# A transformer layer on eight cores: half of the last weight chunks loaded from ACT's DMA queue

### What does this kernel compute?

```python
D_MODEL = 2048; SEQ = 256; D_FF = 5632
def reference(x, mem, ...):
    h = rmsnorm(x, attn_norm[l])
    proj = h @ w_in[l]
    ...
    x = x + jnp.concatenate([o_attn, o_rnn], axis=-1) @ w_out[l]
    x = x + memory_cross_attention(rmsnorm(x, xattn_norm[l]), mem, ...)
    g, u = jnp.split(rmsnorm(x, ffn_norm[l]) @ w_gate_up[l], 2, axis=-1)
    x = x + (jax.nn.silu(g) * u) @ w_down[l]
    return x
```

### What does the change do?

BY_ACT holds every second chunk from the second chunk of g4 to the end of the list. The sync engine skips them. ACT issues each from its own DMA queue, with the same wait for the slot's last user, when its walk through the list has come to chunk BEFORE + LEAD, ahead of its other work at that place. Semaphores, slots and the order of use are the same.

```diff
 LO = S
 XW = LO + S
+BY_ACT = set(range(FIRST["g4"] + 1, END, 2))
...
         def _(sp):
             for c, (g, i) in enumerate(ORDER):
                 weight, col0, tiles = GROUPS[g]
+                if c in BY_ACT:
+                    continue
                 if BEFORE[c] is not None:
 
                     sp.wait_ge(w_used, BEFORE[c] + 1)
...
+            def load(c):
+
+                g, i = ORDER[c]
+                weight, col0, tiles = GROUPS[g]
+                n = col0 // NB * (ROWS[weight] // (KT * P)) + tiles[KT * i] // KT
+                act.wait_ge(w_used, BEFORE[c] + 1)
+                act.dma_start(raw_of(c).rearrange("p k n -> p (k n)"), A[weight][n]).then_inc(loaded[SLOT[c]], 16)
+
             before = {n: c for c, n in WIDE_AT.items()}
             for c in range(END):
+                for later in sorted(BY_ACT):
+                    if BEFORE[later] + LEAD == c:
+                        load(later)
                 if c in WIDE_AT:
                     n = WIDE_AT[c]
                     act.wait_ge(loaded[SLOT[c]], 16 * (USE[c] + 1))
```

### Where does the old version spend its time?

One profiled execution on the slowest core, in us unless ns is written; L12 is line 12 of the kernel. 1 busy time (PEld: TensorE's weight loads), 2 busy tenths in 40 slices (PEclk: granted clock), 3 DMA queues, 4 the chain that ended last, 5 costly groups with the idle time before them and its releaser, 6 DMA issues.

```text
span 662.3 us, 6524 instructions; the slowest of 8 cores (655.5 to 662.3 us)
## 1 busy us (share of the span) xinstructions
PE 565.7 (85%) x2494; PEld 276.4 (42%) x2494; DVE 169.3 (26%) x259; ACT 186.2 (28%) x308; POOL 73.7 (11%) x83
## 2 busy tenths in 40 slices
PE   4899999999999999989999878776776887777775
PEld 3665665666678744537433231221221321212111
DVE  3965256634859413241110000000000000000000
ACT  5824377538669323232211000010000001000000
POOL 4903020121105300030020000000000000000000
PEclk9999999999999999989999989999999699999999
DMA  8997988777899499999999999999999999999994
GB/s 247 315 314 224 300 274 253 243 234 231 267 302 310 134 326 326 335 305 341 334 314 336 330 319 348 325 322 335 317 336 322 315 342 325 321 340 328 313 346 154
DMA packets 56423, 198.74 MB, mean 300 GB/s; under 512 B 6296, under 2 KB 7192, under 8 KB 56392
## 3 DMA queue, kind: packets, MB, share of 16 engines
q1 hardware_dynamic: 53856, 193.22, 89.6%
q10 hardware_dynamic: 1816, 2.83, 2.1%
q0 software_dynamic: 720, 2.27, 1.2%
HBM read 197.38 MB, written 0.92 MB: 299 GB/s over the span
## 4 chain that ended last, share of the span: by engine, by line
DMA 48%; PE 43%; issue 3%; SPq 2%; POOL 2%; ACT 1%; DVE 1%; ACTq 0%; POOLq 0%
PE acc L660 15%; DMA raw_first<-in_w_gate_up 11%; DMA raw_split<-in_w_gate_up 9%; PE acc L649 8%; PE acc L651 7%; PE acc L650 7%; DMA raw_window<-in_w_gate_up 6%; DMA raw_keys<-in_w_gate_up 6%; DMA raw_first<-in_w_down 6%; DMA raw_first<-in_w_in 5%; DMA raw_window<-in_w_down 3%; DMA raw_keys<-in_w_down 3%; PE aux L673 2%; SPq L473 1%; PE acc L673 1%
## 5 line engine op out<-in xcount | busy, mean ns | idle before, releaser
L649 PE MATMUL acc<-w_hi,xT 128*128 128x512 f32 x256 | 107.4, 419 | 12.3 <-ACT w_hi L1137 9.5
L651 PE MATMUL acc<-w_hi,xT 128*128 128x512 f32 x256 | 101.6, 397 | 0.0
L660 PE MATMUL acc<-raw_first,x2T 128*64 128x512 f32 x276 | 73.6, 631 | 23.1 <-DMA raw_first<-in_w_gate_up 22.6
L1467 DVE TENSOR_TENSOR w_lo_first<-raw_first,w_hi 128x1024 fp32r<-128x1024 f32 x53 | 67.7, 1279 | 75.4 <-ACT w_hi L1142 75.4
L650 PE MATMUL acc<-w_lo_first,xT 128*128 128x512 f32 x216 | 85.8, 397 | 0.0
L1438 DVE TENSOR_TENSOR hT<-gate,acc 128x256 f32<-128x256 f32 x11 | 4.6, 422 | 254.3 <-ACT gate L1113 254.3
L649 PEld LDWEIGHTS acc<-w_hi,xT 128*128 128x128 f32 x256 | 48.7, 190 | 50.2 <-issue 32.7
L1142 ACT ACTIVATE w_hi<-raw_first 128x1024 fp32r<-128x1024 f32 x53 | 55.3, 1052 | 25.2 <-DMA raw_first<-in_w_in 12.1
L1108 ACT ACTIVATE accs<-acc,rs 128x512 f32<-128x512 f32 x22 | 15.1, 687 | 143.7 <-PE acc L660 138.2
L651 PEld LDWEIGHTS acc<-w_hi,xT 128*128 128x128 f32 x256 | 48.5, 189 | 11.5
L660 PEld LDWEIGHTS acc<-raw_first,x2T 128*64 128x64 f32 x276 | 15.7, 138 | 70.7 <-DMA raw_first<-in_w_gate_up 51.8
(11 more groups left out here) (251 smaller groups left out, 571.4 us busy)
## 6 DMA issues: line engine op xcount, KB each, us to landing
raw_first<-in_w_in SPq DMA_DIRECT2D x78, 512.0 KB, 7.3
raw_first<-in_w_gate_up SPq DMA_DIRECT2D x67, 512.0 KB, 19.3
raw_window<-in_w_gate_up SPq DMA_DIRECT2D x33, 512.0 KB, 19.2
raw_keys<-in_w_gate_up SPq DMA_DIRECT2D x21, 512.0 KB, 19.5
raw_first<-in_w_out SPq DMA_DIRECT2D x20, 512.0 KB, 11.8
raw_first<-in_w_down SPq DMA_DIRECT2D x15, 512.0 KB, 19.3
raw_values<-in_w_gate_up SPq DMA_DIRECT2D x12, 512.0 KB, 19.3
raw_split<-in_w_gate_up SPq DMA_DIRECT2D x12, 512.0 KB, 19.9
```

Of the source, the lines that this page charges most:

```text
L649: pe.matmul(to, x_h, hi[:, k, :], start=first, stop=False)
L651: mm = pe.matmul(to, x_l, hi[:, k, :], start=False, stop=last)
L660: mm = pe.matmul(bank(g)[k * T:(k + 1) * T, :], stationary(g, tiles[n]), raw_of(c)[:, k, :], start=i == 0, stop=n >= len(tiles) - KT)
L1467: dve.tensor_tensor(lo_of(c), raw_of(c), w_hi[:, n % RING].bitcast(F32), ALU.subtract).then_inc(lo_ready, KT)
```

### How long did it take before?

| quantity | before |
|---|---|
| time of the runs | 695.64, 664.53, 664.65 us; median 664.65 us |
| profiled execution, its own time | 664.11 us |
| its span on the slowest core, core 6 | 662.3 us |
| spans of the 8 cores | 655.5 to 662.3 us |
| PE busy | 565.7 us, 85% of the span |
| ACT busy | 186.2 us, 28% |
| DMA queue q1, the sync engine's | 193.22 MB, 89.6% of 16 engines' span |
| DMA queue q10 | 2.83 MB, 2.1% |

### What happened to the run time?

New time over old: 1.0097, so slower.

| quantity | before | after |
|---|---|---|
| median time of nine runs | 664.53 us | 670.55 us |
| ratio, with its 95% interval | | 1.0097 (1.0066 to 1.0128) |
| profiled execution, span of the slowest core | 662.3 us, core 6 | 665.4 us, core 5 |
| mean span of the 8 cores | 658.7 us | 662.7 us |
| mean granted clock of the 8 cores | 0.992 | 0.959 |

The changed kernel is 1% slower, about 6 us. A few runs on either side in which one die was disturbed are left out of the ratio.

The account below looks back on a forecast made before the run. The prediction took the DMA engines to set the pace of the weight stream from about 300 us on. It summed 664.5 + 0 (transfer) + 0 (ACT) + about 0.5 (tail) = 665 us, with 656 to 673 us for 8 times in 10.

Parts of the forecast that it names:

- The stream is bound by the DMA engines, and a second queue adds no rate: From about 300 us on, DMA engines busy 1.00 of the time at 328 to 331 GB/s gain nothing: 0 us.
- the rival on the faster side: Two queues hide gaps between packets, lifting 329 to 344 GB/s: about 11 us, to 653 us; over 2% faster given 0.07.
- ACT can carry 78 issues: ACT, busy only 3 to 4 us in 50 us, pays 78 issues of 1.05 us or more; counted as 0 us.
- Early chunks of ACT starve TensorE for a while: At the start ACT's chunks, 32 ahead, overtake nearer ones; TensorE starves, but the time comes back; no cost counted.
- The slack of 0.5 us per chunk: If ACT is held at an issue and its copy to accs comes late, TensorE has about 0.5 us per chunk to win back.
- The tail: Behind the last landing, 656.7 to 660.2 us, it stays; unequal queue ends add about 0.5 us, at most 1 to 3.
- The rival by a lower clock: TensorE gaps lower its clock, cutting the rate 6% over 250 us: 15 us, to 680 us; over 2% slower given 0.10.

### Why the forecast held and its terms were off

The forecast was no change beyond 2%, 665 us, between 656 and 673. It came out at 670.55 us, 1.0% slower. The main cause of that 1% is the order in which the last chunks land. ACT issues its chunk as soon as the slot 32 chunks back is free, and its queue lands it in 14 us. The sync queue has a backlog, about 12 chunks in flight (19 us from issue to landing at 1.59 us per chunk), and now gets only a part of the same DMA engines, so its chunks take 34 us instead of 19. TensorE uses chunks strictly in order, so it waits for the sync queue's, while every second chunk lies ready for it far ahead. On the slowest core of the profiled execution the last such wait ends at 637.1 us with 24 chunks of work left, 23.7 us until 661.0, while only 4.83 MB, 14.6 us of transfer, are still to land. Before, one chunk of work was left behind the last landing. The same holds for all eight cores: the last chunk lands at 652.7 us in their mean, against 653.0 us before, but the last matmul on a chunk ends 4.3 to 8.3 us behind that landing, against 1.1 to 1.9 us before. Three experiments show that this is the cost. With the last 44 chunks put back on the sync queue, and 56 of those before them left on ACT's, the kernel took 662.58 us against 661.97, ratio 1.0006 (0.9984 to 1.0029). With only every second one of the last 44 chunks on ACT's queue, 22 in all, the ratio was the full 1.0097 (1.0058 to 1.0135). And with TensorE's work for the last 22 chunks halved and all loads unchanged the ratio fell to 0.9971 (0.995 to 0.9992), while the same halving in the kernel before gave 0.9996 (0.997 to 1.0021).

Point by point:

- The stream is bound by the DMA engines, and a second queue adds no rate: right. It was 330 GB/s before and after at a DMA share of 1.00, so the rival on the faster side, a rate of 344 GB/s, did not come. The Trainium skill says the same on the page "DMA: Bandwidth & Descriptors", section "Issuing engines are not separate DMA queues": DMAs started by different engines run on the same 16 DMA engines, and only issue time is saved. The trace agrees: both queues together moved what one had moved.
- ACT can carry 78 issues: right, and cheaper than thought. An issue that is not held up shows as 0.33 to 0.34 us on ACT's queue, where the forecast took 1.05 us, the sync engine's.
- Early chunks of ACT starve TensorE for a while, but the bytes are needed anyway, so the time comes back: this is the step that failed. The transfer does end no later. TensorE's working time does not come back: while it waits it does nothing, and the work is still to be done when the data is there. Nor is it a passing matter of the start: the lead of ACT's chunks stays for the whole stream, because ACT issues one chunk for each two that TensorE uses, always 32 chunks ahead of its use.
- The slack of 0.5 us per chunk wins it back: the slack is there (a chunk takes 0.86 us when the next is ready, against 1.59 us of transfer), but it can be used only if the data is there in order. In the last stretch the data comes in pairs, one late and one old, and 24 chunks x 0.86 = 20.6 us of work stand against 9.2 chunks of transfer, 14.6 us.
- The tail, counted as 0.5 us, with 1 to 3 us as the most: mis-sized. The measured whole is 1.0097 x 664.5 - 664.5 = 6.4 us (4.4 to 8.5), and the runs put it in the tail: with the last 44 chunks in order nothing was left of it, or at most 1.9 us by the upper end of that interval (0.29%). When ACT issued its chunks 16 chunks later, 8 chunks instead of 24 were left after the last wait on the slowest core, and the ratio was 1.0036 (1.0011 to 1.0061).
- The rival by a lower clock: the clock did fall, to 0.77 from 400 to 450 us on the slowest core against 1.00 before, after TensorE's busy time had dropped to 13.9 and 12.4 us in two stretches of 20 us (360 to 400 us). But it did not cut the transfer rate by the 6% that this rival wanted, and no cost of it over the stream could be measured: with the last 44 chunks in order, one core ran at 0.77 to 0.81 from 350 to 550 us, the mean clock of all cores was 0.950 against 0.988, and the mean span was 657.3 us, as before. It shows where it falls into the last unbroken run: the first 20 matmuls behind the last wait took 6.21 us on the slowest core, at a granted clock of 0.73, and 4.51 us on core 0, at 1.00. That is 1.7 us of the slowest core's time in that execution.

### What carries over to other kernels?

With a stream bound by transfer, look at the order in which chunks land, not only at the rate. The end is the last wait for data plus the work still left, and here a second queue with less in it than the first made every second chunk early and the others late. No way of sharing the loads between two queues was faster here than one queue. Before splitting one ordered stream over two queues, compare the time from issue to landing on both; if they differ, hold back the faster one (issuing 16 chunks later took the ratio from 1.0097 to 1.0036), or keep the last chunks, at least one round of the slots, on one queue (44 chunks here: 1.0006; there are 32 slots). And to test whether an engine's work is on the path, check in the trace that the edit really shortened it.

### What was not expected of the hardware?

- Leaving out one of the two tiles of each chunk, whose 64 stationary columns each fill half of the array, saved nothing: 38 matmuls in 16.47 us, 76 in 16.48 us. Halving the 512 columns that stream through did shorten the work: 76 matmuls took 10.00 us on one core, against 16.48 us.
- With the same columns left out of the kernel before, the granted clock was 0.50 at the end, where it had been 1.00 with the whole work, and the last eight matmuls took 1.95 us instead of 1.09.
- With both queues in use, the queue that held few requests landed its chunks in 14 us and the one with a backlog in 34 us, at the same total rate. An estimate from these rows: each queue lands one chunk in 2 x 1.59 = 3.18 us, so 14 us are about 4 chunks in flight and 34 us about 11, against 19 / 1.59 = 12 on the one queue before. The Trainium skill, page "DMA: Bandwidth & Descriptors", section "Queues, rings and completion order", says that each DMA engine takes turns between its queues packet by packet; a request in a short queue then waits less than one in a long queue, which these two medians bear out.
- An issue took 0.33 us on ACT's queue and 1.05 us on the sync engine's where neither was held up. Why, no run here shows.
